# Layer 1 of a two-layer mixture-of-experts block: the router also run on the stream ahead of the attention, and two experts taken from it first

**Trace summary.** How to read it: one execution, slowest core, us unless ns; L and a number is a source line. 1 busy time by engine, 2 the same in 40 slices (tenths; PEclk the granted TensorE clock), 3 DMA queues, 4 the chain that set the end, 5 groups by cost and what they waited for, 6 DMA issues and landing times.

```text
span 2446.8 us, 31468 instructions
## 1 busy us (share of the span) xinstructions
PE 2227.8 (91%) x12046; PEld 1601.8 (65%) x12047; DVE 555.7 (23%) x1484; ACT 512.2 (21%) x1203; POOL 47.9 (2%) x54
## 2 busy tenths in 40 slices
PE   5998998899987798959977699999999999999998
PEld 2445643566654654736644578888888878888887
DVE  1233635111110415521100213222000223141002
ACT  0103832111111405411211222211000222201001
POOL 0002101000000100000000000000000000000000
PEclk9999999899999899979988899999999999999999
DMA  9457933975899520079999643343343433343330
GB/s 368 164 189 265 407 139 115 332 249 177 312 383 380 211 47 1 4 278 333 374 380 384 242 154 138 109 167 129 113 184 126 171 119 123 138 150 131 133 121 18
DMA packets 229240, 486.66 MB, mean 199 GB/s; under 512 B 25240, under 2 KB 33560, under 8 KB 228632
## 3 DMA queue, kind: packets, MB, share of 16 engines
q1 hardware_dynamic: 184992, 413.15, 46.9%
q10 hardware_dynamic: 33896, 33.36, 4.5%
q0 software_dynamic: 10256, 38.80, 4.1%
HBM read 439.93 MB, written 46.27 MB: 199 GB/s over the span
## 4 chain that ended last, share of the span: by engine, by line
PE 76%; DMA 6%; SPq 5%; issue 4%; DVE 2%; POOLq 2%; ACT 1%; POOL 1%; ACTq 1%; DVEq 0%
PE PS L756 14%; PE PS L1038 12%; PE PS L945 9%; PE PS L735 6%; PE PS L647 6%; PE PS L973 5%; PE PS L1051 5%; SPq L1989 4%; PE PS L1014 3%; PE PS L651 3%; DMA W<-in_moe_w 2%; POOLq L262 2%; PE PS L1058 2%; PE PS L947 2%; PE PS L759 1%
## 5 line engine op out<-in xcount | busy, mean ns | idle before, releaser
L756 PE MATMUL PS<-h,ring 128*128 128x256 f32 x1568 | 354.8, 383 | 1.0 <-ACT h L1292 1.0
L756 PEld LDWEIGHTS PS<-h,ring 128*128 128x128 f32 x1568 | 292.0, 190 | 48.7 <-issue 5.5
L1038 PE MATMUL PS<-h,ring 128*128 128x256 f32 x1408 | 304.2, 379 | 0.0
L1038 PEld LDWEIGHTS PS<-h,ring 128*128 128x128 f32 x1408 | 267.5, 190 | 36.4
L945 PE MATMUL PS<-ring,W 128*64 128x256 f32 x992 | 235.9, 399 | 24.6 <-DMA ring<-in_moe_w 20.1
L947 PE MATMUL PS<-ring,W 128*64 128x256 f32 x992 | 236.1, 399 | 0.0
L945 PEld LDWEIGHTS PS<-ring,W 128*64 128x64 f32 x992 | 142.7, 145 | 93.3 <-issue 53.1
L647 PE MATMUL PS<-a,ring 128*128 128x512 f32 (+1 forms) x416 | 160.1, 540 | 1.6 <-DVE a L1446 1.6
L947 PEld LDWEIGHTS PS<-ring,W 128*64 128x64 f32 x992 | 142.6, 145 | 0.0
L1812 DVE TENSOR_TENSOR W<-W,PS 64x256 f32<-64x256 f32 x90 | 38.1, 423 | 440.2 <-ACT W L1344 438.8
L647 PEld LDWEIGHTS PS<-a,ring 128*128 128x128 f32 x416 | 79.0, 194 | 76.1 <-issue 68.4
(11 more groups left out here) (280 smaller groups left out, 2503.5 us busy)
## 6 DMA issues: line engine op xcount, KB each, us to landing
ring<-in_moe_w SPq DMA_DIRECT2D x60, 2048.0 KB, 20.0
ring<-in_w_in SPq DMA_DIRECT2D x26, 2048.0 KB, 7.8
ring<-in_mod_w SPq DMA_DIRECT2D x24, 2048.0 KB, 17.7
W<-in_moe_w SPq DMA_DIRECT2D x20, 2048.0 KB, 22.1
a<-in_moe_w SPq DMA_DIRECT2D x10, 2048.0 KB, 20.4
ring<-in_w_ffn_gate SPq DMA_DIRECT2D x10, 2048.0 KB, 7.8
ring<-in_w_ffn_up SPq DMA_DIRECT2D x10, 2048.0 KB, 7.9
ring<-in_w_ffn_down SPq DMA_DIRECT2D x10, 2048.0 KB, 7.6
```

Source lines behind the costliest of these rows:

```text
L756: mm = pe.matmul(PS[:, D_PS[g % 2], 0:TS], w[:, c, e["c0"]:e["c0"] + P], h[:, 0, c, :], start=(c == 0), stop=(c == KC - 1))
L1038: mm = pe.matmul(PS[:, 4 * part + m, 0:TS], w[:, c, m * P:m * P + P], h[:, 0, c, :], start=(c == 0), stop=(c == KC - 1))
```

**Timings so far.**

| | before |
|---|---|
| median of 3 runs | 2451.33 us (2451.29 to 2455.09) |
| profiled execution, its own time | 2448.66 us |
| profiled execution, span | 2446.8 us |
| mean granted TensorE clock | 0.963 |
| PE busy | 2227.8 us (91%) |
| DMA moved | 486.66 MB, mean 199 GB/s |

**Computes.**

```python
def hier_moe(h, w_group, b_group, w_router, b_router, w1, w3, w2):
    g_logits = h @ w_group + b_group                       # 4 groups
    _, g_idx = lax.top_k(g_logits, 1)
    g_w = jnp.take_along_axis(jax.nn.softmax(g_logits, -1), g_idx, -1)
    e_logits = (h @ w_router + b_router).reshape(t, 4, 8)  # 32 experts
    e_in = jnp.take_along_axis(e_logits, g_idx[:, :, None], 1)[:, 0]
    top_v, top_i = lax.top_k(e_in, 2)
    weights = g_w * jax.nn.softmax(top_v, -1)
    experts = g_idx * 8 + top_i
    ...
    def expert_block(a):
        xb, e = a
        return (jax.nn.silu(xb @ w1[e]) * (xb @ w3[e])) @ w2[e]

def first_block(...):
    for i in range(2):
        ...
        o_lat, o_ctx = mixer(a_lat, a_ctx)                 # attention of the layer
        h_lat = layer_norm(ALPHA * h_lat + mods[:, :, 2] * o_lat, ln_g[i, 0], ln_b[i, 0])
        f_lat = modulate(h_lat, mods[:, :, 3], mods[:, :, 4])
        y_lat = moe(f_lat)                                 # layer 0: also the 256 context tokens
        h_lat = layer_norm(ALPHA * h_lat + mods[:, :, 5] * y_lat, ln_g[i, 1], ln_b[i, 1])
```

**Change tried.** While the projections of layer 1 run, GpSimd applies the MoE's modulation to the stream as it stands before the attention, and TensorE runs layer 1's router on it (in group 8, 9 and 12 of the projections). VectorE counts the tokens of each expert and takes the two experts with the largest counts among those of at most 56 tokens. SyncE loads the weights of these two into the first two buffer sets as soon as the guess and the slots are there: the slots of the ring are those of tiles 2 to 7 of the layer, so the last two loads wait for the two tiles of the output projection. When the real router has run, the two guessed experts are put first in the order (with at least one block each, also if no token chose them); the others follow by their number of blocks. The third expert's load comes when the rows have been scattered. The real router's result is used for everything else. Layer 0 keeps its order.

```diff
--- before.py
+++ after.py
@@ -124,6 +124,9 @@
         w12 = sb("w12", [P, 2, 4])
         dest_i = sb("dest_i", [P, 2, 4], I32)
         eidx = sb("eidx", [P, 4, 8], U32)
+        guess = sb("guess", [P, 2])
+        guess_i = sb("guess_i", [1, 2], I32)
+        guess_idx = sb("guess_idx", [P, 8], U32)
 
 
 
@@ -540,6 +543,14 @@
 
             return PS[:, 4 * s + c // 2, c % 2 * TS:c % 2 * TS + TS]
 
+        guess_in = carve(6144, KC, TS)
+        guess_rows = carve(11776, TS)
+        GS, gat = {}, 14848
+        for name, shape in (("L", (2, 36)), ("gmx", (2,)), ("oh", (2, 4)), ("em", (2, 32)), ("emx", (2, 8)), ("A", (2, 32)),
+                            ("count", (NE,)), ("light", (NE,)), ("key", (NE,)), ("top", (8,)), ("idx", (2,)), ("first", (1,)), ("both", (1,))):
+            GS[name] = carve(gat, *shape)
+            gat += int(np.prod(shape))
+
         def wide(ap, T):
             return ap.rearrange("p (s t) -> p s t", s=2) if T == 512 else ap
 
@@ -659,6 +670,26 @@
                         tail_stats("moe0_1", 1)
                     if tag == "proj1" and g == 2:
                         tail_centre("moe0_1", 1)
+                    if tag == "proj1" and g == 8:
+                        pe.wait_ge(sem("router_weights"), 96)
+                        for c in range(KC):
+                            if c % 2 == 0:
+                                pe.wait_ge(sem("guess_in"), c + 2)
+                            half = 64 * (c % 2)
+                            mm = pe.matmul(PS[half:half + 64, 4, 0:TS], wgr[:, c, :], guess_in[:, c, :], start=(c < 2),
+                                           stop=(c >= 6), skip_group_check=True)
+                        mm.then_inc(sem("logit_rows"), 1)
+                    if tag == "proj1" and g == 9:
+                        pe.wait_ge(sem("logit_rows_copied"), 2)
+                        for tt in range(2):
+                            mm = pe.matmul(PS[:, 5, tt * 36:tt * 36 + 36], guess_rows[:, tt * P:tt * P + P], C("both_halves"),
+                                           start=True, stop=True)
+                        mm.then_inc(sem("logits"), 1)
+                    if tag == "proj1" and g == 12:
+                        pe.wait_ge(sem("chosen"), 2)
+                        for tt in range(2):
+                            mm = pe.matmul(PS[:, 5, 128:128 + NE], C("ones"), GS["A"][:, tt, :], start=(tt == 0), stop=(tt == 1))
+                        mm.then_inc(sem("counted"), 1)
                     if tag == "proj0" and g % 2 == 1 and g < 16:
                         modulation_rows(0, 4 + g // 2)
                     if tag == "proj0" and g % 2 == 0 and 2 <= g < 18:
...
@@ -1103,6 +1134,9 @@
                 n_rms = 0
                 if rpb:
                     act.wait_ge(sem("rpb_spread"), 16 * 7)
+                    act.dma_start(wgr[:, :, 0:4], A["wgT"][:, 1]).then_inc(sem("router_weights"), 16)
+                    act.dma_start(wgr[:, :, 4:36], A["wrT"][:, 1]).then_inc(sem("router_weights"), 16)
+                    act.dma_start(bgr[:, :], A["bgr"][1:2, :].to_broadcast([P, 36])).then_inc(sem("router_weights"), 16)
                     tail_squares("moe0_1", 1, range(KC))
 
                 def root(g):
@@ -1128,6 +1162,9 @@
                     root(g - 1)
                     if rpb and g == 1:
                         tail_norm("moe0_1", 0, 1)
+                    if rpb and g == 8:
+                        act.wait_ge(sem("logit_rows"), 2)
+                        act.activation(guess_rows, PS[:, 4, 0:TS], ACT.Copy).then_inc(sem("logit_rows_copied"), 1)
                     if rpb and g in (4, 6, 8, 10):
                         bias_in((g - 4) // 4, (g - 4) // 2 % 2)
                 root(len(L) - 1)
@@ -1235,7 +1272,8 @@
                 act.wait_ge(sem("router_cleared"), l + 1)
                 act.dma_start(wgr[:, :, 0:4], A["wgT"][:, l]).then_inc(sem("router_weights"), 16)
                 act.dma_start(wgr[:, :, 4:36], A["wrT"][:, l]).then_inc(sem("router_weights"), 16)
-                act.dma_start(bgr[:, :], A["bgr"][l:l + 1, :].to_broadcast([P, 36])).then_inc(sem("router_weights"), 16)
+                if l == 0:
+                    act.dma_start(bgr[:, :], A["bgr"][l:l + 1, :].to_broadcast([P, 36])).then_inc(sem("router_weights"), 16)
                 for g in range(KC):
                     act.wait_ge(*at(tag, "mm", g + 1))
                     if g >= 2:
...
@@ -1459,6 +1497,46 @@
             link(dve.tensor_tensor(neglam[:, 3:4], neglam[:, 2:3], neglam[:, 1:2], ALU.subtract))
             link(dve.tensor_scalar(neglam[:, 0:1], neglam[:, 3:4], -LAM_INIT, None, ALU.add))
 
+            def guess_choices():
+                dve.wait_ge(sem("router_weights"), 96)
+                dve.wait_ge(sem("logits"), 2)
+                L, oh, em = GS["L"], GS["oh"], GS["em"]
+                link(dve.tensor_tensor(L, PS[:, 5, 0:72].rearrange("p (t e) -> p t e", e=36),
+                                       bgr[:, :].unsqueeze(1).to_broadcast([P, 2, 36]), ALU.add))
+                link(dve.tensor_reduce(GS["gmx"], L[:, :, 0:4], AX.X, ALU.max))
+                link(dve.tensor_tensor(oh, L[:, :, 0:4], GS["gmx"].unsqueeze(2).to_broadcast([P, 2, 4]), ALU.is_equal))
+                link(dve.tensor_scalar(oh, oh, -NEG, NEG, ALU.mult, ALU.add))
+                for t in range(2):
+                    ins = dve.tensor_tensor(em[:, t, :].rearrange("p (g e) -> p g e", g=4),
+                                            L[:, t, 4:36].rearrange("p (g e) -> p g e", g=4),
+                                            oh[:, t, :].unsqueeze(2).to_broadcast([P, 4, 8]), ALU.add)
+                link(ins)
+                for t in range(2):
+                    ins = dve.max(GS["emx"][:, t, :], em[:, t, :])
+                link(ins)
+                dve.tensor_tensor(GS["A"], em, GS["emx"][:, :, 1:2].to_broadcast([P, 2, NE]), ALU.is_ge)\
+                   .then_inc(sem("chosen"), 1)
+
+            def guess_experts():
+                dve.wait_ge(sem("counted"), 2)
+                key, top, idx = GS["key"], GS["top"], GS["idx"]
+                count, light = GS["count"], GS["light"]
+                link(dve.tensor_copy(count, PS[:, 5, 128:128 + NE]))
+                link(dve.scalar_tensor_tensor(out=light, in0=count, scalar=56.0, in1=count, op0=ALU.is_le, op1=ALU.mult))
+                link(dve.scalar_tensor_tensor(out=light, in0=light, scalar=64.0, in1=count, op0=ALU.mult, op1=ALU.add))
+                link(dve.scalar_tensor_tensor(out=key, in0=light, scalar=float(NE), in1=C("iota")[:, 0:NE],
+                                              op0=ALU.mult, op1=ALU.subtract))
+                link(dve.max(top, key))
+                link(dve.max_index(guess_idx[:, :], top, key))
+                link(dve.tensor_copy(idx, guess_idx[:, 0:2]))
+                link(dve.tensor_scalar(GS["first"], C("expert"), idx[:, 0:1], 2.0, ALU.is_equal, ALU.mult))
+                link(dve.scalar_tensor_tensor(out=GS["both"], in0=C("expert"), scalar=idx[:, 1:2], in1=GS["first"],
+                                              op0=ALU.is_equal, op1=ALU.add))
+                dve.scalar_tensor_tensor(out=guess[:, 0:1], in0=GS["both"], scalar=-1024.0, in1=C("expert"),
+                                         op0=ALU.mult, op1=ALU.add)
+                dve.tensor_scalar(guess[:, 1:2], GS["both"], 1.0, None, ALU.min)
+                dve.tensor_copy(guess_i[0:1, :], idx[0:1, :]).then_inc(sem("guessed"), 1)
+
             def project(tag, L):
                 n_rms = n_rope = 0
                 for g, e in enumerate(L):
@@ -1479,6 +1557,10 @@
                         link(dve.tensor_tensor(d, d, C("cos"), ALU.mult))
                         dve.tensor_tensor(d, d, b, ALU.add).then_inc(sig(tag, "roped"), 1)
                         n_rope += 1
+                    if tag == "proj1" and g == 10:
+                        guess_choices()
+                    if tag == "proj1" and g == 13:
+                        guess_experts()
                     if tag == "proj0" and g % 2 == 0 and g < 16:
                         take_mod_tile(0, 4 + g // 2)
 
@@ -1695,8 +1777,8 @@
                 nt = T // P
                 L, f, A2, both = R["L"][:, 0:nt], R["f"], R["A"][:, :, 0:nt, :], R["AB"][:, 0:nt, :]
                 ge, ohg, gmx, gm2 = R["ge"][:, 0:nt, :], R["ohg"][:, 0:nt, :], R["gmx"][:, 0:nt], R["gm2"][:, 0:nt]
-                dve.wait_ge(sem("router_weights"), 48 * (l + 1))
-                dve.wait_ge(sem("logits"), l + 1)
+                dve.wait_ge(sem("router_weights"), 128 if l else 48)
+                dve.wait_ge(sem("logits"), 2 * l + 1)
                 link(dve.tensor_tensor(L, PS[:, 3, 0:36 * nt].rearrange("p (t e) -> p t e", e=36),
                                        bgr[:, :].unsqueeze(1).to_broadcast([P, nt, 36]), ALU.add))
                 G = L[:, :, 0:4]
@@ -1737,11 +1819,14 @@
                 ins.then_inc(sem("earlier_tiles"), 1)
 
```

(42 more changed lines are left out.)

**Outcome.** New time over old: 0.9943, so faster.

| | before | after |
|---|---|---|
| median of 6 runs | 2453.16 us (2451.29 to 2459.66) | 2440.19 us (2433.45 to 2444.8) |
| ratio | | 0.9943, 95% interval 0.9923 to 0.9964 |
| profiled execution, span | 2446.8 us | 2442.8 us |
| PE busy | 2227.8 us | 2236.5 us |

The kernel is 13 us faster by the medians, 14 us by the ratio (0.0057 of 2453). The two profiled executions are only 4 us apart: that of after is one of its slowest (2444.6 us, 4.4 us above its median), and that of before (2448.66 us) lies 4.5 us under its median. A second trace of after, further down, is used as a check.

What follows compares the result with a forecast made beforehand. Layer 1's expert loop was taken as bound first by TensorE, then by DMA: last weights 17 us earlier, 7 us of it before the first block, less 4 us of added work, 13 us off: 2438 us, range 2429 to 2449.

Steps and rivals of the forecast that it cites:

- The two phases and the held sets: Layer 1's expert loop: TensorE-bound at 12.4 us a block until near 1178, then DMA-bound, eight experts at 17.6 us, 141 us.
- Moves two experts' 12.6 MB into the attention: Weights of two experts in layer 1 load during the attention, where DMA is almost idle, instead of in the expert loop.
- 7 us less before the first block: Before layer 1's expert loop, scatter and row load run nearly alone, so the first block starts an estimated 7 us sooner.
- The absolute times of the start: Layer 1's first expert block was forecast to start near 1068 us on the trace's clock.
- 4 us for the guess: Cost of router matmuls and small groups in the projections, ScalarE issues, GpSimd's work and about 25 VectorE operations: 4 us.
- three more issues on ScalarE: Part of the guess's forecast 4 us cost: ScalarE issues three more.
- The way to the slower side: A guessed expert without tokens makes a sixteenth, 18 places, three more experts, 53 us: 2491 us; held unlikely, slower 0.09.
- Behind the last weights: Stretch after layer 1's last weights land, near 1323 instead of 1340.13; the forecast gave no change of time after it.
- the sum: Whole kernel: 17 us less until the last weights land, 4 us given back, so 13 us off, 2438 us.
- 10 us in the loop: From layer 1's first expert matmul to the last weights' landing: 255 us, 10 us less than before.

**Why the prediction was right.**

The prediction said 2438 us, 13 us less, and the kernel took 2440.19 us, 13 us less than before (ratio 0.9943, 0.9923 to 0.9964).

**Main cause.** Two things together make the gain, and neither makes it alone. Two short experts in front free two buffer sets after one block each instead of after three and two, so that DMA is put to work sooner; and their weights, loaded during the attention, are there when TensorE wants them. With both, and no guess to compute, the kernel was 16.4 us faster than before; with the order alone it was unchanged (ratio 1.0000, 0.9991 to 1.0009); with the early loads alone 4.2 us faster. TensorE's waits for weights in the expert loop were 25.3 us before, 28.0 us with the order alone, 27.3 us with the early loads alone, and 17.0 us with both; in the changed kernel they were 19.7 us. From the first expert matmul to the landing of the last weights it was 265.1 us before and 255.0 and 251.9 us in two traces of the changed kernel; the start before it is 5.1 and 5.6 us shorter. With the order alone TensorE's pace of 12.4 us a block holds for two steps more at the end, and 12.9 us are lost in the second and third block, whose weights came late.

**The two phases and the held sets: right.** The prediction took the loop as bound by TensorE until the last multi-block expert's set is free and by DMA after that, and got 1323 - 1068 = 255 us from the first expert matmul to the last weights, 10 us less than before. It was 255.0 us in the first trace, and that this fits to the tenth is luck: one step of it was 2.8 us late for a reason that no one had foreseen (last section), and the second trace, without it, had 251.9 us.

**"Moves two experts' 12.6 MB into the attention": right as a fact, but by itself worth little.** The prediction didn't say how the gain splits. With these bytes moved and the old order kept, SyncE reloaded its sets at 1109.48 and 1160.43 us, in the kernel before at 1109.75 and 1160.74 us, and from 1099.96 to 1119.96 us DMA moved 170 GB/s where it had moved 373 GB/s.

**7 us less before the first block: it was 5.1 to 5.6 us** (31.5 and 31.0 us from the router's first matmul to the first expert matmul, against 36.6 us). The last part of the scatter fell from 9.54 to 3.49 us. But the first rows didn't fly alone: they took 7.38 and 6.85 us (6.50 us before), since the third expert's loads are issued at the same moment as theirs. With those loads held until the rows had landed, the rows took 2.81 us and the start 26.9 us. That kernel was 3 us faster still by the medians, which is not clear of the noise. The Trainium skill, "DMA: Bandwidth & Descriptors", section "Queues, rings and completion order", says that each DMA engine takes turns between the queue rows that have work, a packet at a time. The traces fit this, in that two transfers of 128 KB on ScalarE's queue take more than twice as long (7.38 against 2.81 us) beside SyncE's weights; the turns themselves they don't show.

**The absolute times of the start were 9 us off.** The first block was put at 1068 us and came at 1076.85 us. Of this, 3.5 us stood already when the projections began (829.27 against 825.75 us), and that isn't the change: three kernels without any guess began them at 829.70, 830.59 and 832.00 us. Another 3.5 us came between there and the router, nearly all of it the guess, for which the prediction has its own term; and 2 us are the start's shortfall.

**4 us for the guess: right as far as it can be told.** Computing the guess without using it cost 3.7 us (ratio 1.0015, 1.0004 to 1.0026), and the three groups of matmuls add 2.97 us to the projections, so that little is left for some 20 VectorE operations and GpSimd's eight. The prediction's "three more issues on ScalarE" are two: three are added and one of layer 1's is dropped.

**The way to the slower side: it wasn't open.** A guess that no token chose was to make a sixteenth expert and 18 places. The tokens' counts by the reference's own router are 14 experts in layer 1; the fifteenth place of before was a filler, so one miss would have taken that place. And the guess hit: it saw 48 and 19 tokens for experts 27 and 0, and they got 24 and 56, one block each. The trace alone could not tell a filler from an expert.

**Behind the last weights: a term that the prediction left at nothing.** From their landing to the next block's first projection it was 47.7 us before, and 51.9 and 49.6 us in the changed kernel. In both of its traces w1 and w3 of the last block took 2.2 us longer than before, at a granted clock of 0.81 and 0.80 in the 13 us after the landing, and 1.00 before (TensorE switches between 1.2 and 2.4 GHz). In the 10 us ahead of the landing TensorE had been busy 3.96 us in these two traces, and 8.42 us before. With both changes and no guess it was 8.41 us, the clock 1.00 and the whole 47.7 us again. The clock in the last block goes with how long TensorE waited just before; no run sets that by itself.

**How close the sum is.** The prediction gains 7 us at the start and 10 us in the loop, and gives back 4 us. The second trace of the changed kernel gains 5.6 us at the start and 13.2 us in the loop, and gives back 3.3 us from the projections to the router and 1.9 us behind the last weights: 13.6 us less in all. The mechanism is borne out; that the sum is right to the microsecond owes something to errors that cancel.

**What to carry to other kernels.**

In a loop over weights that lie in few buffer sets, the order of the work decides when DMA may start again: put one short item for each early-loaded set first, and the long ones behind them. Here this paid only with the short items' weights there before the loop; try the order and the early load together, since each by itself may measure as little or nothing (0 and 4.2 us here, 16.4 us together). And look whether bulk loads start together with a small transfer that the next stage waits for: held back until it had landed, they let the loop begin 4 us sooner here, though of that no gain clear of the noise was left in the whole.

**What the runs showed of the hardware.**

Small transfers take two to three times as long beside weights in flight. The last part of the scatter took 9.54, 9.71 and 10.07 us in the three kernels that load weights right after the router, and 3.49 or 3.50 us in the five traces of kernels that don't; the first rows took 2.81 us alone and 5.92 to 7.38 us beside weights.

Waiting for weights costs TensorE more than the wait. With the order alone changed, the second and third block took 12.9 us more than the 12.4 us each of the next ones; 8.4 us of this were waits, and the other 4.5 us were matmuls at a lower granted clock (0.91 and 0.82, against 1.00).

Where TensorE first enters the third expert's part of the loop, it stood idle in the midst of a group of matmuls, with no data to wait for: 3.48 us in the kernel that computes the guess without using it, 2.37 us in the changed one, 1.76 us in that with the third expert's loads held, 0.68 us before. With order and early loads and no guess it was 2.25 us, in the second expert's part. TensorE's timeline where the guess is computed and not used:

```profile
1148.66 0.38 PE L976 MATMUL PS<-a,W 128*64 128x256 f32 x1
1152.51 0.58 PE L976 MATMUL PS<-a,W 128*64 128x256 f32 x1 [3.48 <-issue]
```

One transfer of the instruction queue falls into the stretch from 1147 to 1155 us:

```profile
q8 instruction: 1, 0.02, 0.8%
```

Such a transfer lies beside each of these stalls. In the changed kernel's second trace, which has no stall there, it came earlier, between 1085 and 1098 us, before TensorE got to that part at about 1101 us. So the instructions may have come late, beside the weights, but no run isolates it. The step in which the stall falls is late by 2.8 us in the changed kernel's first trace and by 5.4 us where the guess is computed and not used, and not at all in the changed kernel's second trace.
